# Hybrid encoder block on 8 cores: attention items placed by a count of engine time, down stage in pairs of token blocks, last tile by rows

**Profiler page.** How to read it: one execution, slowest core, us unless ns; L and a number is a source line. 1 busy time by engine, 2 the same in 40 slices (tenths; PEclk the granted TensorE clock), 3 DMA queues, 4 the chain that set the end, 5 groups by cost and what they waited for, 6 DMA issues and landing times.

```text
span 4727.1 us, 88859 instructions; the slowest of 8 cores (4708.7 to 4727.1 us)
## 1 busy us (share of the span) xinstructions
PE 4440.7 (94%) x30236; PEld 2096.4 (44%) x30236; DVE 2219.6 (47%) x4002; ACT 2455.1 (52%) x4084; POOL 854.8 (18%) x959
## 2 busy tenths in 40 slices
PE   6788899999999999989999999999999999998988
PEld 3343344444444444444444444444444444444443
DVE  3354554545353452532556455454535345253254
ACT  3344353545646557477433435364564655746731
POOL 1021120302112030120121212030211203012020
PEclk9889999999999999999999999999999999999999
DMA  9879736345362543623646363634536254362354
GB/s 307 284 245 317 240 128 204 128 154 185 112 219 90 157 156 112 188 94 103 201 143 222 126 210 128 206 128 156 183 112 218 90 159 154 108 192 94 103 161 134
DMA packets 212131, 786.29 MB, mean 166 GB/s; under 512 B 24122, under 2 KB 24242, under 8 KB 200436
## 3 DMA queue, kind: packets, MB, share of 16 engines
q1 hardware_dynamic: 201716, 746.72, 49.3%
q0 software_dynamic: 9984, 33.89, 1.9%
HBM read 713.40 MB, written 67.13 MB: 165 GB/s over the span
## 4 chain that ended last, share of the span: by engine, by line
PE 84%; DMA 6%; ACT 4%; issue 3%; DVE 2%; SPq 1%; POOL 0%; DVEq 0%; ACTq 0%; POOLq 0%
PE ps L1116 25%; PE ps L970 13%; PE ps L1125 12%; PE ps L1028 9%; PE ps L1025 7%; PE ps L1148 6%; PE ps L1135 6%; PE ps L1092 4%; ACT PT L1259 3%; DMA wts_s<-ring 2%; PE ps L1107 1%; DMA ring<-wts_s 1%; DMA V<-wts 1%; DMA KT<-w_ada 1%; DVE TMP L1439 1%
## 5 line engine op out<-in xcount | busy, mean ns | idle before, releaser
L1259 ACT ACTIVATE PT<-ps,nb 128x512 bf16<-128x512 f32 (+3 forms) x2304 | 1326.5, 658 | 571.5 <-PE ps L1135 570.0
L1116 PE MATMUL ps<-h2T,ring 128*128 128x512 bf16 x5632 | 1300.4, 383 | 28.4 <-DVE TMP L1439 14.8
L1116 PEld LDWEIGHTS ps<-h2T,ring 128*128 128x128 bf16 x5632 | 528.5, 98 | 618.5 <-issue 55.9
L1125 PE MATMUL ps<-ring,G 128*128 128x512 bf16 x2816 | 658.6, 381 | 9.4 <-ACT ring L1175 7.7
L1439 DVE SCALAR_TENSOR_TENSOR TMP<-TMP,ps 128x512 f32<-128x512 f32 x352 | 241.7, 687 | 767.4 <-ACT TMP L1251 767.4
L1028 PE MATMUL ps<-hT,ring 128*128 128x512 bf16 x2048 | 479.1, 382 | 24.9 <-DVE TMP L1419 13.0
L1523 POOL TENSOR_SCALAR rstd<-mv 128x1 f32<-128x1 f32 x128 | 64.5, 504 | 2274.4 <-DVE mv L1426 2274.4
L970 PE MATMUL ps<-hT,ring 128*128 128x512 bf16 x2048 | 465.1, 384 | 10.2 <-DMA ring<-wts_s 5.7
L1251 ACT ACTIVATE TMP<-ps 128x512 f32<-128x512 f32 x352 | 210.7, 598 | 428.9 <-PE ps L1116 420.0
L1135 PE MATMUL ps<-QY,KT 64*128 64x512 bf16 (+3 forms) x2304 | 366.2, 365 | 56.5 <-ACT PT L1259 39.7
L1148 PE MATMUL ps<-V,PT 128*128 128x65 bf16 x8448 | 359.4, 195 | 37.9 <-ACT PT L1259 21.0
(11 more groups left out here) (167 smaller groups left out, 4193.1 us busy)
## 6 DMA issues: line engine op xcount, KB each, us to landing
ring<-wts_s SPq DMA_DIRECT2D x960, 512.0 KB, 4.4
V<-wts SPq DMA_DIRECT2D x33, 1024.0 KB, 18.5
xres<-x SPq DMA_DIRECT2D x64, 512.0 KB, 17.5
wts_s<-ring SPq DMA_DIRECT2D x64, 512.0 KB, 18.9
y<-xres POOLq DMA_DIRECT2D x64, 512.0 KB, 6.8
KT<-wts SPq DMA_DIRECT2D x31, 1024.0 KB, 17.5
G<-xT SPq DMA_DIRECT2D x112, 256.0 KB, 7.2
bc<-modrow SPq DMA_DIRECT2D x32, 512.0 KB, 9.6
```

What stands on the lines that cost most here:

```text
L1116: last = e.matmul(ps[u.b][:, :], lhsT=w[:, kc, (fc % 2) * 128:(fc % 2 + 1) * 128], rhs=h2T[:, kc, :], start=kc == 0, stop=kc == 7)
L1125: last = e.matmul(ps[u.b][:, :], lhsT=G[:, fc, s4 * 128:(s4 + 1) * 128], rhs=w[:, fc - 4 * g, :], start=fc == 0, stop=fc == 21)
L1259: e.activation(out=PT[:, sl + x, q0:512], in_=ps[b][:, q0:512], func=AF.Exp, bias=nb[:, kt, 2 * hp + x:2 * hp + x + 1]).then_inc(sem(u.e[x ...
```

**Old kernel.**

| | before |
|---|---|
| time, median of 3 runs | 4731.79 us (4726.16 to 4786.84) |
| profiled execution, its own time | 4728.62 us |
| its span, slowest core | 4727.1 us (all cores 4708.7 to 4727.1) |
| PE (TensorE matmul) busy | 4440.7 us, 94% |
| ACT (ScalarE) busy | 2455.1 us, 52% |
| DVE (VectorE) busy | 2219.6 us, 47% |
| POOL (GpSimd) busy | 854.8 us, 18% |
| mean granted TensorE clock | 0.984 |
| PE's share of the chain that ended last | 84% |
| PE busy in the first 118 us | 79.58 us |
| DMA busy share from 472 to 590 us | 0.75 |

**Computes.**

```python
h = x * (1.0 + sc1) + sh1
proj = h @ w_in[l]                       # (B, S, 7 x 512 + 8 + 2048)
ya = hgrn2_mixer(aq, af, ai, ag, lower_bounds[l], hgrn_norm_w[l])   # gated linear recurrence
yb = forgetting_attention(bq, bk, bv, bf, fox_f_bias[l])            # causal, 8 heads of 64
merged = gate_a * (ya @ w_branch_a[l]) + gate_b * (yb @ w_branch_b[l])
x = layer_norm(ALPHA * x + (1.0 + g1) * (merged @ w_out[l]), ln1_w[l], ln1_b[l])
h = x * (1.0 + sc2) + sh2
ffn = (jax.nn.silu(h @ w_ffn_gate[l]) * (h @ w_ffn_up[l])) @ w_ffn_down[l]
x = layer_norm(ALPHA * x + (1.0 + g2) * ffn, ln2_w[l], ln2_b[l])
```

**Patch.**

- A function places the attention items of tile i+1: it walks over the units and adds up the time of PE, ACT and DVE by a table of costs. It lays in an item where the longer of ACT's and DVE's queues is ahead of PE by no more than a limit and 1.7 us of other PE work lie since the last item. It takes the smallest limit by which all items fit. The units that it walks over are tile i's rest of Fg and Fu, all D, and tile i+1's first gate and branch units up to two units before the first BB; before, 72% of the items were spread evenly over Fg and Fu, the rest in halves over D, the last four halves in the gate and branch units.
- The masks of the diagonal blocks are a unit of their own (mk), behind the PV and fin of the same item; before they were part of QK on VectorE. TURN = 1 leaves yT where it was.
- The D units go over two token blocks at a time, so that two banks are held in place of four, and six ring slots stay in use until the second pair is through.
- The last step of the recurrence (N3) comes one place later.
- In the last tile the O units go by token blocks, both halves together; the D units' second half goes one token block at a time, each followed by its normalisation, affine steps and store. ln2b is loaded ahead into the space of hT.
- The weight loader's edits (RAW_TWICE, closed staging places) have no case in which they apply here, since RAW_TWICE is empty and every weight is first used in tile 0.

```diff
--- before.py
+++ after.py
+COST = {"G8": (1.73, 0.6, 0.2), "GA": (1.73, 0.6, 0.0), "GB": (1.73, 0.6, 0.0), "BA": (0.87, 0.0, 0.6), "BB": (0.87, 0.0, 1.3),
+        "O": (1.73, 0.0, 1.9), "T1": (0.44, 0.3, 0.3), "Fg": (1.73, 0.6, 0.6), "Fu": (1.73, 0.0, 0.6), "wbf": (0.8, 0.1, 0.1),
+        "QK": (0.32, 1.14, 0.0), "mk": (0.0, 0.0, 0.4), "fin": (0.0, 0.0, 1.1), "yT": (0.25, 0.0, 0.4),
+        "rT": (0.22, 0.5, 0.0), "rA": (0.22, 0.0, 0.6), "rK": (0.22, 0.0, 0.65), "rO": (0.45, 0.6, 0.0), "rS": (0.0, 0.0, 1.1),
+        "N2": (0.0, 0.0, 0.6), "N3": (0.25, 0.5, 0.0), "nrm1": (0.0, 1.24, 0.0), "nrm2": (0.0, 1.24, 0.0), "aff2": (0.0, 0.0, 1.25),
+        "conv": (0.0, 0.35, 0.15), "e": (0.0, 1.2, 0.7), "scan": (0.0, 0.0, 1.1), "cum": (0.25, 0.0, 0.7)}
+
+
+def cost(u):
+    if u[0] == "D":
+        last = u[3] == 5
+        return (0.43 if last else 0.87), 0.0, (1.9 if last else 0.0)
+    if u[0] == "PV":
+        return 0.57, 0.0, 0.0
+    return COST.get(u[0], (0.0, 0.0, 0.0))
+
+
+def paced(main, side, limit, lo):
+
+    out = []
+    pe = act = dve = 0.0
+    todo = deque(side)
+    gap = 9.0
+    for p, unit in enumerate(main):
+        c = cost(unit)
+        pe += c[0]
+        gap += c[0]
+        act = max(act, pe) + c[1] if c[1] else act
+        dve = max(dve, act if unit[0] == "Fg" else pe) + c[2] if c[2] else dve
+        out.append(unit)
+        if p < lo or not todo or max(act, dve) - pe > limit or gap < 1.7:
+            continue
+        for u in todo.popleft():
+            c = cost(u)
+            pe += c[0]
+            act = max(act, pe) + c[1] if c[1] else act
+            dve = max(dve, pe) + c[2] if c[2] else dve
+            out.append(u)
+        gap = 0.0
+    return out, len(todo)
+
+
+def pace(main, side, lo=0):
+
+    for k in range(200):
+        out, left = paced(main, side, 0.05 * k - 2.0, lo)
+        if not left:
+            return out
+    raise ValueError("no room for %d items" % left)
...
 def attention_items(i, NT):
     t = i % NT
     kts = [4 * t, 4 * t + 2] + list(range(0, 4 * t, 2))
     steps = [(hp, kt) for hp in range(4) for kt in kts]
     items = []
-    turn = []
+    turns = []
     for n, (hp, kt) in enumerate(steps):
         item = [("QK", i, hp, kt, 4 * (n % 2)), ("QK", i, hp, kt + 1, 4 * (n % 2) + 2)]
+        if turns and turns[0][0] <= n:
+            item.append(("yT", i, turns.pop(0)[1]))
         if n:
-            item += turn
-            turn = []
             hq, kq = steps[n - 1]
             item.append(("PV", i, hq, kq, 4 * ((n - 1) % 2)))
             if kq == kts[-1]:
                 item.append(("fin", i, hq))
-                turn = [("yT", i, hq)]
+                turns.append((n + TURN, hq))
+        if kt >= 4 * t:
+            item += [("mk", i, hp, kt), ("mk", i, hp, kt + 1)]
         items.append(item)
     hq, kq = steps[-1]
-    items.append(turn + [("PV", i, hq, kq, 4 * ((len(steps) - 1) % 2)), ("fin", i, hq)])
+    items.append([("yT", i, h) for n, h in turns] +
+                 [("PV", i, hq, kq, 4 * ((len(steps) - 1) % 2)), ("fin", i, hq)])
     items.append([("yT", i, hq)])
     return items
 
...
     r.append([("N3", i, 2)])
     r.append([("N2", i, 3)])
+    r.append([])
     r.append([("N3", i, 3)])
...
-        m = spread(m, tail, 0, lim - 2)
+        if i == 0:
+            m = spread(m, tail, 0, lim - 2)
+        else:
+            lim = m.index(("BB", i, 0, 0)) - 2
+            m = pace(ahead + m[:lim], attention_items(i, NT), 1) + m[lim:]
         L += m
         O = [("O", i, nh, s4) for nh in range(2) for s4 in range(4)]
         norms = [("nrm1", i, s4) for s4 in range(4)]
@@ -173,7 +235,9 @@
         for fc in range(22):
             f += [("Fg", i, fc), ("Fu", i, fc)]
         if last:
-            L += O[0:6] + mix(O[6:8], norms[0:2]) + norms[2:4]
+            for s4 in range(4):
+                L += norms[max(s4 - 1, 0):s4] + [("O", i, 0, s4), ("O", i, 1, s4)]
+            L.append(norms[3])
...
-            rf = spread(rest + f, recurrence_items(i + 1), 0, n_rest + 6)
+            rf = spread(rest + f, recurrence_items(i + 1), 0, n_rest + 7)
...
-        for nh in range(2):
-            d += [("D", i, nh, g, s4) for g in range(3) for s4 in range(4)]
-            d += [("D", i, nh, g, s4) for s4 in range(4) for g in range(3, 6)]
-        tail = []
-        if not last:
-            items = attention_items(i + 1, NT)
-            nf = int(len(items) * 0.72)
-            f = spread(f, items[:nf], 1, len(f))
-            rest = split_items(items[nf:])
-            nd = len(rest)
-            d = spread(d, rest[:nd - 4], 0, len(d) - 3)
-            tail = rest[nd - 4:]
+        for nh in range(1 if last else 2):
+            for r in ((0, 1), (2, 3)):
+                d += [("D", i, nh, g, s4) for g in range(4) for s4 in r]
+                d += [("D", i, nh, g, s4) for s4 in r for g in (4, 5)]
+        if last:
+
+            d.insert(2, ("bcl", i, 2, "ln2b"))
+            for s4 in range(4):
+                d += [("D", i, 1, g, s4) for g in range(5)]
+                if s4:
+                    d += [("nrm2", i, s4 - 1), ("aff2", i, s4 - 1, 0), ("aff2", i, s4 - 1, 1), ("out", i, s4 - 1)]
+                d.append(("D", i, 1, 5, s4))
+            L += f + d + [("nrm2", i, 3), ("aff2", i, 3, 0), ("aff2", i, 3, 1), ("out", i, 3)]
+            break
         d.insert(d.index(("D", i, 1, 5, 2)), ("nrm2", i, 0))
         d.insert(d.index(("D", i, 1, 5, 3)), ("nrm2", i, 1))
-        d += [("bcl", i, 0, "ln2b")] + ([("nrm2", i, 2), ("nrm2", i, 3)] if last else [])
-        L += f + d
-    i = NTI - 1
-    for s4 in range(4):
-        L += [("aff2", i, s4, 0), ("aff2", i, s4, 1), ("out", i, s4)]
+        d.append(("bcl", i, 0, "ln2b"))
+        ahead = f + d
...
-            if kt >= 4 * (i % NT):
-                u.mask = [tick("v_mask"), tick("v_mask")]
-                ready.append(u.mask[1])
+            T["PT", i, hp, kt] = (sl, u.e)
             T["PT", sl] = ready
             T["explast", i] = u.e[1]
+        elif k == "mk":
+            i, hp, kt = a
+            u.sl, u.e = T["PT", i, hp, kt]
+            u.mask = [tick("v_mask"), tick("v_mask")]
+            T["PT", u.sl] = T["PT", u.sl] + [u.mask[1]]
...
+    def bcv(slot):
+        return bc[:, slot, :] if slot < 2 else hTf
...
-            elif k == "QK" and a[2] >= 4 * (a[0] % NT):
-                i, hp, kt, sl = a
+            elif k == "mk":
+                i, hp, kt = a
+                sl = u.sl
                 q0 = (kt - 4 * (i % NT)) * 128
```

More of the change, by code:

```diff
@@ L31 @@
 N_W = 64
+RAW_TWICE = frozenset()
+TURN = 1
 def spread(main, side, lo=0, hi=None):
@@ L75, in split_items @@
     for item in items:
-        qk = [u for u in item if u[0] == "QK"]
+        qk = [k for k, u in enumerate(item) if u[0] == "QK"]
         if len(qk) == 2:
-            out.append([qk[0]])
-            out.append([qk[1]] + [u for u in item if u[0] != "QK"])
+            out.append(item[:qk[1]])
+            out.append(item[qk[1]:])
         else:
@@ L269, in weave_loads @@
     pieces = []
-    seen = set()
+    uses = {}
     cur = {}
+    caches = L.index(("G8", 2, "K", 0)) if ("G8", 2, "K", 0) in L else len(L)
     for n, u in enumerate(L):
@@ L274, in weave_loads @@
         for pid in begin:
-            p = Piece(pid, not isinstance(pid, int) or pid not in seen)
-            seen.add(pid)
+            times = 2 if pid in RAW_TWICE else 1
+            uses[pid] = uses.get(pid, 0) + 1
+            p = Piece(pid, not isinstance(pid, int) or uses[pid] <= times)
+            p.stores = p.raw and not p.ada and uses[pid] == times
             p.first = n
@@ L291, in weave_loads @@
     stage_free = deque((s, 0) for s in range(NSTG))
+    open_stages = set(range(NSTG))
     raws = [p for p in pieces if p.raw]
@@ L304, in weave_loads @@
     for p in raws:
+        if p.first > caches - 8 and 0 in open_stages:
+            open_stages -= {0, 3}
+            stage_free = deque(x for x in stage_free if x[0] in open_stages)
+            done = deque(x for x in done if x.stage in open_stages)
         if not stage_free:
@@ L322, in with_loads @@
     for p in ring:
-        if p.raw:
+        if p.stores:
             ins.setdefault(p.first + 1, []).append(("store", p))
-        else:
+        if not p.raw:
             ins.setdefault(p.slot_from, []).append(("load", p))
@@ L391, in number @@
     pt_free = [[] for _ in range(8)]
-    bc_free = [[], []]
-    bc_in = [None, None]
+    bc_free = [[], [], []]
+    bc_in = [None, None, None]
     pv = [None, None]
@@ L472, in number @@
             i, slot, what = a
-            u.free = bc_free[slot]
+            u.free = bc_free[slot] if slot < 2 else [T["GBlast", i]]
             bc_free[slot] = []
@@ L508, in number @@
             elif kind == "V":
-                u.stage = last_cast + [T["ada_pe"]] if i == 2 else []
+                u.stage = last_cast + [T["ada_pe"]] if i in (2, 4) else []
                 u.war = T.get(("PVlast", i - 1))
```

(11 more changed lines are left out.)

**Predicted.** TensorE was taken to set the time, with only its idle time and clock to win: -50 (waits) - 8 (clock) - 6 (end) + 4 (first tile) = -60 us. Forecast 4672 us, 8 times in 10 between 4630 and 4715.

**Outcome.** Faster: a run takes 2.5% less time than it did.

The changed kernel takes 0.9746 of the time of the kernel before (95% interval 0.9704 to 0.9788), 2.5% faster. Three of its runs took 4599.98, 4612.21 and 4614.74 us; in two others (4786.2 and 5218.94 us) one die ran at a lower clock, and such runs count in the recorded median of 4699.2 us but in no ratio or comparison here.

The account below looks back on a forecast made before the run.

Parts of the forecast that it names:

- The three largest waits, 75.5 us: TensorE's waits for attention exponentials and VectorE's gate half, 600 to 4560 us: two thirds of 75.5 us, say 50 us, go.
- It is a matter of place, not of ScalarE's load: Where a tile of many items starts, TensorE idles 14.4 and 13.4 us in two 118 us windows; ScalarE is 71% busy.
- The clock would give back 8 us: The same two windows had 0.96 and 0.94 of the clock, 12 us lost; shorter gaps take back 8 us.
- TensorE's busy time stays as it is: Whole kernel: TensorE is busy 4440.7 of 4727.1 us, its work unchanged; only idle time and clock can be won.
- The pairs cost 4 us in the first tile: First tile's down stage wants six weight pieces in half the time while they come as float32: 4 us charged, an estimate.
- By rows, the end wins 6 us: Kernel's end: only one token block is left after the last matmul, shortening the 15 us there by about 6 us.
- The other side: Queue count misses banks, masks, down weights; 50 and 8 us unwon, pairs cost some 15 us: 4740 us, no own chance.
- Placing by queues: Attention items: placing by queues, with two more free down-stage banks, should take some 50 us off the three largest waits.

**Why the prediction was right in its direction and half the size.**

The prediction was 4672 us, 60 us faster, between 4630 and 4715 us. The three runs that count took 4600 to 4615 us, some 120 us faster, below the range. The recorded median, 4699.2 us, lies inside it by luck: it is halfway between a run of 4612.21 us and one of 4786.2 us. I had given 0.13 to faster by over 2%, and that is what came.

**The main cause.** The attention items now stand whole and one at a time between units of other work, and 60 more of them stand in the down stages (182 against 122 in tiles 2 to 14), where the pairs of token blocks leave them four free banks. PE's idle time in the gate and up stages of these tiles fell from 100 to 34 us. With the new places but the down stage in its old order the kernel took 1.0149 of the time before, with the pairs but the old places 0.9946, with both 0.9746. The kernel before with nothing changed but an even spread by PE's time over its gate and up units took 0.9885.

These runs split what the gate, up and down stages of tiles 2 to 14 lost together, 109.1 us (2638.0 to 2528.9 us). The even spread gives 60.1 us of it (1959.8 to 1899.7 us with the same items), the pairs 23.2 us (down stages 678.2 to 655.0 us with the same items). The other 25.8 us come from moving items: the gate and up stages fell by a further 87.7 us for 51 items, 1.7 us each, and the down stages rose by 61.9 us for 60. This split is an estimate, since no run has the pairs with the even spread and the old share. Outside these stages the gate and branch units of tiles 2 to 15 became 26 us shorter, with ten items fewer; they did so with the old down order too (1137.4 us) and not with the old places (1166.0 us).

What joins the two parts is the price of an item in the down stage. A down stage without items takes 38.1 us (that of the last tile, on every core at full clock), so 13 of them 495.3 us; the rest, divided by the items, is 2.24 us for a whole item with four banks held, 1.50 us for two half items with four banks held, 1.31 us for two half items in pairs, and 1.22 us for a whole item in pairs (902.2, 678.2, 655.0 and 716.9 us less 495.3, over 182, 122, 122 and 182 items). Moving an item pays only where this price is below what it saves in the gate and up stages, 1.4 to 1.7 us, where ScalarE and VectorE have the gates to do as well. With half items, four banks held and an even spread, 44 more items moved into the down stages cost 1.8 us each there and saved 1.4 us each in the gate and up stages, and the ratio went from 0.9885 to 0.9905.

Point by point:

- *The three largest waits, 75.5 us, would lose 50 us.* Right: they fell to 19.2 us, by 56.3 us (the scores and PV for the exponentials, and the gate units for VectorE).
- *It is a matter of place, not of ScalarE's load.* Right. With the same 72% of the items in the gate and up stages, but spread by PE's time and not by list units, the kernel before took 0.9885 of its time.
- *The clock would give back 8 us.* Right in kind, and low: time lost to a granted clock below 1 (length times one less the clock) fell from 77.3 to 63.8 us over the whole span of the slowest core, and in the gate and up stages 2 to 14 from 18.8 to 2.6 us by the medians of the cores. In the kernel before, the clock fell where PE had stood idle: in the window from 2006 to 2124 us PE was idle for 14.4 us and the clock was 0.96, and after waits of 0.72 and 1.38 us eight matmuls took 3.51 us (4299.36 us) at a granted clock of 0.51, the level of 1.2 GHz, where eight take 1.89 us at 2.4 GHz. But idle time alone doesn't bring the clock down: with the new places and the old down order PE stood idle for 176 of the 902 us of the down stages, in waits of up to 1.51 us, and the granted clock there was 1.00 throughout. What tells the two cases apart isn't settled. PE's timeline of the kernel before:

```profile
4298.93 0.59 PE L1148 MATMUL ps<-V,PT 128*128 128x65 bf16 x14 [1.38 <-ACT PT L1259]
4299.36 3.51 PE L1116 MATMUL ps<-h2T,ring 128*128 128x512 bf16 x8
4302.80 0.62 PE L1135 MATMUL ps<-QY,KT 64*128 64x512 bf16 x4
```

- *TensorE's busy time stays as it is, and only idle time and clock can be won; this is the step that failed.* I took PE's busy time as fixed because its work is. It fell by 47.1 us with the same 30236 matmuls. The slowest core won 56.5 us more than my sum (116.5 in place of 60 us): 39.1 us of them are busy time (47.1 less the 8 us given to the clock) and 17.4 us idle time (69.4 in place of 50 + 6 - 4 = 52 us). A wait costs more than the gap that the trace shows, since matmuls in a row overlap and a broken row does not: two score matmuls alone cover 0.39 us, four in a row 0.60 us, so the second pair adds 0.21 us. Where a wait broke the row, the second pair began 1.91 us after the first, 1.70 us late, and the trace shows 1.51 us of that as idle. An item in two halves covers 0.18 us more than a whole one for the same reason. The score matmuls went from 366.2 to 334.7 us of busy time at the same length of one, 31.5 us. Matmuls at half clock are busy time as well, and the time lost to the clock fell by 13.5 us; together this is about what went. The profile models where a matmul ends, so the border between busy and idle is less sure than their sum. The Trainium skill ("TensorE: Matmul & The Clock Gate", Step-by-step: what each phase is for) says that the drain of one matmul overlaps the fill of the next, and so a stream of them costs less each than one by itself; the trace agrees, with 380 ns as the length of one 512-column matmul and 1.89 us for eight in a row.
- *The pairs cost 4 us in the first tile.* Wrong sign: the start and tiles 0 and 1 became 19.4 us shorter on the slowest core (776.3 to 756.9 us), 13 us by the medians of the cores. The down stage of tile 0 did grow, from 55.8 to 79.0 us, with 15 items in it in place of 6 half ones, and the next stage shrank from 106.3 to 82.1 us. Which part of the change did it isn't settled: with the old places (758.3 us) all of it stays by the medians, with the old down order (763.0 us) most of it.
- *By rows, the end wins 6 us.* Wrong: from the last matmul to the end it takes 22.8 us in place of 19.5, and the last tile as a whole 153.1 us in place of 146.6. The four other kernels with the new last tile took 151.7 to 153.2 us for it, the two others with the old one 146.1 and 146.5, so it is this part of the change that cost some 6 us. I counted what is left after the last matmul and not that VectorE works in order. It takes 8.06 us for a token block, since it stands for 3.00 us of them until that block is normalised, while PE puts out the 129 matmuls of its last 28.01 us without a break, so VectorE falls behind.
- *The other side: the count misses banks, and TensorE waits elsewhere.* This is just what happens with the new places and the old down order: 149.6 us of waits of the scores for exponentials. The pairs are what keeps it from happening in the change.
- *Placing by queues brings the gain.* The prediction named it as the cause beside the banks. The count of ScalarE's and VectorE's queues isn't needed: whole items spread evenly by PE's time alone gave 0.9741 (0.9713 to 0.9770). In the one profiled run of each, the median core took 4581 us with the count and 4591 us without, the slowest 4611 and 4598 us, so a gain of some 10 us by the count on most cores is possible and not shown.

Not foreseen was a new wait on the two slowest cores, for the next tile's input, on which more below.

**What to carry to other kernels.**

Spread side work by the busy engine's time, not by places in the program's list: units that cost that engine nothing make neighbours of items that should be apart. Here this alone took the kernel to 0.9885 of its time. Before work is moved into a stage, count the PSUM banks that the stage leaves free against what one item takes; here an attention item at the same place cost 1.22 us with four banks free and 2.24 us with two. And when waits are short and many, count also the overlap that each of them breaks and the clock: 69.4 us of idle time went, and 47.1 us of busy time with it.

**What the runs showed that I had not expected.**

The slowest core of the changed kernel loses some 20 us to a wait for its loads. On core 0 PE waited 21.2 us for hT (the scaled input of the next tile, which ScalarE makes from what is loaded into G and FB) and on core 1 for 19.3 us; cores 3 and 5 waited 0.3 and 0.5 us, and on the other four cores there is no such wait from 600 to 4440 us. With the clock that was lost there, the stages between the down stage and the next gate and up stage took 1168.9 and 1166.4 us on cores 0 and 1 and 1133.9 to 1136.7 us on cores 3, 5, 6 and 7. DMA view of the kernel after, core 0 and then core 2 (KB each, median us from issue to landing):

```profile
G<-xT SPq DMA_DIRECT2D x112, 256.0 KB, 8.6
FB<-xT SPq DMA_DIRECT2D x16, 256.0 KB, 21.4
```

```profile
G<-xT SPq DMA_DIRECT2D x112, 256.0 KB, 6.5
FB<-xT SPq DMA_DIRECT2D x16, 256.0 KB, 16.1
```

The same loads of the same size land later on core 0, and its span is 4610.6 us against 4561.4 on core 2. Cores 3 and 5, almost without the wait, have the loads of G as late (8.4 and 8.5 us) and only those of FB earlier (18.6 and 19.3 us). ScalarE on core 0 stood for 55.9 us, in 14 waits, for the loads of FB before it could make hT. In the kernel before core 1, the slowest, waited 3.0 us for hT with landings of 7.2 and 18.9 us.

It isn't the kernel's speed that brings this wait. The kernel with whole items spread evenly by PE's time is as fast and waited at most 4.6 us for hT on any core; the one with an item after every 1.7 us of other work is slower (4688.0 us) and waited 4.0 to 19.6 us on all eight. So it goes with where the items stand. By which step they delay the input isn't shown, and no run took the loads earlier.
